# Feed-forward up projections by seven quarter products instead of eight, in fp32, with sums of weights on GpSimd

**Profiler page.** How to read it: one execution, slowest core, us unless ns; L and a number is a source line. 1 busy time by engine, 2 the same in 40 slices (tenths; PEclk the granted TensorE clock), 3 DMA queues, 4 the chain that set the end, 5 groups by cost and what they waited for, 6 DMA issues and landing times.

```text
span 2963.7 us, 34166 instructions
## 1 busy us (share of the span) xinstructions
PE 2523.2 (85%) x15247; PEld 1805.0 (61%) x15247; DVE 580.0 (20%) x1340; ACT 434.3 (15%) x893; POOL 151.2 (5%) x274
## 2 busy tenths in 40 slices
PE   6989887555656565567999999999999999999999
PEld 4667663111211211214888777888888886788888
DVE  3555532000000000001101433110020034232000
ACT  4343321000000000001000135010010012530000
POOL 0454310000000000000000000000000000000000
PEclk9989889878877877878999999999999999999999
DMA  7534449999999999999434343444453343444430
GB/s 245 150 101 129 122 141 415 426 427 427 427 428 427 428 427 428 427 428 375 162 108 170 128 145 140 142 142 139 151 174 126 124 168 120 151 142 142 149 128 36
DMA packets 209279, 686.44 MB, mean 232 GB/s; under 512 B 36684, under 2 KB 73965, under 8 KB 183533
## 3 DMA queue, kind: packets, MB, share of 16 engines
q1 hardware_dynamic: 204781, 683.74, 60.1%
q10 hardware_dynamic: 4352, 0.53, 0.1%
HBM read 680.04 MB, written 4.19 MB: 231 GB/s over the span
## 4 chain that ended last, share of the span: by engine, by line
PE 67%; DMA 26%; SPq 2%; DVE 2%; ACT 2%; issue 1%; ACTq 0%; DVEq 0%
PE bank L1717 22%; PE bank L1742 10%; DMA slab_ring_more<-in_moe_w_up 8%; PE bank L1843 8%; DMA slab_ring<-in_moe_w_up 7%; DMA slab_ring_more<-in_moe_w_down 6%; PE bank L381 5%; DMA slab_ring<-in_moe_w_down 5%; PE bank L1702 3%; PE bank L1766 3%; PE bank L1364 2%; PE bank L1786 2%; SPq L1271 1%; PE bank L410 1%; PE bank L1906 1%; PE bank L636 1%
## 5 line engine op out<-in xcount | busy, mean ns | idle before, releaser
L1717 PE MATMUL bank<-layer_uT,slab_ring 128*128 128x256 f32 x2560 | 553.2, 379 | 0.0
L1717 PEld LDWEIGHTS bank<-layer_uT,slab_ring 128*128 128x128 f32 x2560 | 486.4, 190 | 66.1
L1364 PE MATMUL bank<-slab_ring,chosen_xT 128*32 128x512 f32 x1248 | 198.3, 771 | 128.7 <-DMA slab_ring<-in_moe_w_up 71.5
L1742 PE MATMUL bank<-ffn_hidden,slab_ring 128*128 128x256 f32 x1408 | 304.5, 379 | 0.0
L1742 PEld LDWEIGHTS bank<-ffn_hidden,slab_ring 128*128 128x128 f32 x1408 | 267.5, 190 | 36.4
L1843 PE MATMUL bank<-layer_uT,slab_ring 128*128 128x256 f32 x1024 | 233.7, 382 | 0.0
L1364 PE MATMUL bank<-slab_ring_more,chosen_xT 128*32 128x512 f32 x800 | 136.9, 819 | 91.8 <-DMA slab_ring_more<-in_moe_w_up 48.5
L1843 PEld LDWEIGHTS bank<-layer_uT,slab_ring 128*128 128x128 f32 x1024 | 189.9, 190 | 31.2 <-issue 7.7
L1364 PEld LDWEIGHTS bank<-slab_ring,chosen_xT 128*32 128x32 f32 x1248 | 38.7, 126 | 278.3 <-DMA slab_ring<-in_moe_w_up 114.7
L1364 PEld LDWEIGHTS bank<-slab_ring_more,chosen_xT 128*32 128x32 f32 x800 | 25.5, 132 | 197.6 <-DMA slab_ring_more<-in_moe_w_up 80.6
L381 PE MATMUL bank<-uT,slab_ring 128*128 128x512 f32 (+1 forms) x384 | 142.6, 528 | 2.0 <-DVE gate_total L1089 2.0
(11 more groups left out here) (385 smaller groups left out, 2491.9 us busy)
## 6 DMA issues: line engine op xcount, KB each, us to landing
slab_ring<-in_w_up SPq DMA_DIRECT2D x44, 2048.0 KB, 8.0
slab_ring<-in_moe_w_up SPq DMA_DIRECT2D x39, 2048.0 KB, 46.5
slab_ring<-in_moe_w_gate SPq DMA_DIRECT2D x39, 2048.0 KB, 45.4
slab_ring<-in_moe_w_down SPq DMA_DIRECT2D x38, 2048.0 KB, 46.3
slab_ring<-in_w_in SPq DMA_DIRECT2D x28, 2048.0 KB, 7.9
slab_ring_more<-in_moe_w_down SPq DMA_DIRECT2D x26, 2048.0 KB, 46.6
slab_ring_more<-in_moe_w_gate SPq DMA_DIRECT2D x25, 2048.0 KB, 45.2
slab_ring_more<-in_moe_w_up SPq DMA_DIRECT2D x25, 2048.0 KB, 46.1
```

Source lines behind the costliest of these rows:

```text
L1364: ins = nc.tensor.matmul(out[32 * c:32 * c + 32, 0:cols], x, slot_of((q * EXPERT_SLABS + i) % NRE).rearrange("p (k n) -> p k n", k=2 if co ...
L1717: i = nc.tensor.matmul(bank[:, (j % 2) * T:(j % 2 + 1) * T], w[:, k * 512 + j * P:k * 512 + (j + 1) * P], x[:, k, :], start=(j % 2 == 0 an ...
L1742: i = nc.tensor.matmul(ps[4 + m // 2][:, (m % 2) * T:(m % 2 + 1) * T], w[:, (k - k0) * D + m * P:(k - k0) * D + (m + 1) * P], hid[:, k, :] ...
```

**Old kernel.**

| | before |
|---|---|
| median of 3 runs | 2964.99 us (2962.91 to 2965.58) |
| time of the profiled execution | 2965.53 us |
| its span in the profile | 2963.7 us |
| PE busy | 2523.2 us (85%) |
| PEld busy (weight loads, overlapping PE) | 1805.0 us (61%) |
| VectorE / ScalarE / GpSimd busy | 580.0 / 434.3 / 151.2 us |
| line 1717 in the chain that ended last | 22% of the span |

**Reference program.**

```python
def swiglu_ffn(h, w_up, w_down):
    gate, up = jnp.split(h @ w_up, 2, axis=-1)
    return (jax.nn.silu(gate) * up) @ w_down

def second_block(x, ...):
    for l in range(2):
        x = x + 0.5 * swiglu_ffn(rms_norm(x, g_ffn1[l]), w_up1[l], w_down1[l])
        ...
        x = x + 0.5 * swiglu_ffn(rms_norm(x, g_ffn2[l]), w_up2[l], w_down2[l])
    return x
```

**Patch.** A slab's weights are cut into four quarters (512 input features by 256 output features), the activations into four (512 features by 128 tokens). The Winograd form of the two-by-two product makes the result from seven quarter products in place of eight, with sums of weights S1 to S4 (GpSimd, per slab), sums of activations T1 to T4 (VectorE, once per projection) and additions to the results (in PSUM, on ScalarE and on VectorE). Slabs 1 to 10 of each of the four up projections are computed so. Sums and copies lie in tiles that are idle at that time. The semaphores of the counts are renamed and renumbered.

```diff
 def ffn(n):                                              # TensorE
     first_slab((0, 2)[n], "up_ps")
-    for s in range(1, banks // 2):
...
-        used(columns(uT, lambda b, s=s: (2 * s + b) % 4, "up_ps", before))
+    for s in range(1, UP):
+        w = take().rearrange("p (k n) -> p k n", k=KC)
+        S1, S2, S3, S4 = wsum[s % 2]
+        T1, T2, T3, T4 = xsum
+        X, Y, Z = (ps[3 * (s % 2) + i][:, 0:T] for i in range(3))
+
+        def product(out, a, x, start=False):
+            for j in range(2):
+                for k in range(4):
+                    i = nc.tensor.matmul(out[:, j * P:(j + 1) * P], a[:, k, j * P:(j + 1) * P], x[:, k, :],
+                                         start=(start and j == 0 and k == 0), stop=(k == 3), skip_group_check=True)
+            return i
+        ...
+        product(X, w[:, 0:4, 0:256], uT[:, 0:4, 0:P], start=True).then_inc(ly.next("up_ps"), 1)
+        product(Z, w[:, 4:8, 0:256], uT[:, 4:8, 0:P], start=True).then_inc(ly.next("up_ps"), 1)
+        if s == 1:
+            pe.wait_ge(ly.sem["xsums"], ly.value(l, "xsums", xsum_at(n, 2)))
+        pe.wait_ge(ly.sem["wsums"], ly.value(l, "wsums", wsum_at(n, s, 2)))
+        pe.wait_ge(ly.sem["up_copy"], ly.value(l, "up_copy", copied_at(n, s, C_P1)))
+        product(X, S2, T2).then_inc(ly.next("up_ps"), 1)
+        product(Y, S1, T1, start=True).then_inc(ly.next("up_ps"), 1)
+        if s == 1:
+            pe.wait_ge(ly.sem["xsums"], ly.value(l, "xsums", xsum_at(n, 4)))
+        pe.wait_ge(ly.sem["wsums"], ly.value(l, "wsums", wsum_at(n, s, 4)))
+        pe.wait_ge(ly.sem["up_copy"], ly.value(l, "up_copy", copied_at(n, s, C_U2)))
+        product(X, S3, T3).then_inc(ly.next("up_ps"), 1)
+        pe.wait_ge(ly.sem["up_copy"], ly.value(l, "up_copy", copied_at(n, s, C_P5)))
+        product(Y, S4, uT[:, 4:8, P:]).then_inc(ly.next("up_ps"), 1)
+        pe.wait_ge(ly.sem["joined"], ly.value(l, "joined", joined_at(n, s, J_22)))
+        used(product(X, w[:, 4:8, 256:512], T4))

 def ffn(n):                                              # ScalarE, after each of the first, third and fourth product
+            p1, u2, p5 = kept[s % 2]
+            copied(E_P1, p1, X)
+            copied(E_P6, u2, X)
+            gate_joined(0, 0, J_11)
+            copied(E_P5, p5, Y)
+            gate_joined(1, 1, J_22)
+            gate_joined(0, 1, J_12)

 def ffn(n):                                              # VectorE: out = src + own, then SiLU or the multiplication
+            joined(0, 0, J_11, E_P2, C_P1, Z, p1)
+            joined(1, 1, J_22, E_P7, C_P5, X, p5)
+            joined(0, 1, J_12, E_P3, C_U2, Y, u2)

+def gpsimd(pool):
+    for l in range(LAYERS):
+        for n in range(2):
+            for s in range(1, UP):
+                ...
+                pool.wait_ge(env.full[layer_slot(i)], full_at(l, i))
+                pool.wait_ge(env.slab_free, through(l, i - 2))
+                summed(nc.gpsimd.tensor_tensor(S1, A21, A22, ALU.add))
+                ...
+                summed(nc.gpsimd.tensor_tensor(S2, S1, A11, ALU.subtract))
+                summed(nc.gpsimd.tensor_tensor(S3, A11, A21, ALU.subtract))
+                ...
+                summed(nc.gpsimd.tensor_tensor(S4, A12, S2, ALU.subtract))
```

More of the change, by code:

```diff
@@ L1643, in second_block @@
         "l_self": 76, "lam_x": 1, "ug": 24, "gate_sc": 4, "down_ps": 6, "q_sc": 2, "nsq": 12, "nsum_ps": 3, "nred": 6, "nroot": 3, "xn": 24,
-        "up_ps": 22, "gate_act": 22, "hid": 22, "res": 12,
+        "up_ps": 122, "gate_act": 40, "hid": 44, "xsums": 8, "wsums": 80, "up_copy": 60, "joined": 60, "res": 12,
         "qk_ps": 4, "qk_sq": 8, "qk_sum_ps": 8, "qk_root": 8, "qk_norm": 8, "v_ps": 2, "v_out": 4,
@@ L1647, in second_block, with quarter, up_at, joined_at @@
         "lx_ps": 2, "xr0": 4, "xr": 4, "ra_ps": 3, "r": 4, "ix_ps": 3, "i": 4, "lg_ps": 2, "lgelu": 4, "g_ps": 4, "gate": 8,
-        "lam_y": 1, "lam": 1, "ix": 4, "lexp": 1, "ltanh": 1, "lsqrt": 1, "lru": 4,
+        "lam": 1, "ix": 4, "lru_act": 4, "lru": 4,
         "s_ps": 8, "s_masked": 8, "s_max": 8, "s_exp": 8, "p_norm": 8, "pT_ps": 16, "pT": 16, "o_ps": 8, "o_out": 8,
         "yl_ps": 2, "ml": 4, "ya_ps": 2, "m": 4, "wo_ps": 2})
+    wsum = [[buf[:, 4 * half:4 * half + 4, :] for buf in pair for half in range(2)] for pair in
+            ((qn, kn), (vtok[:].rearrange("p t (k n) -> p (t k) n", n=T), ig))]
+    xsum = [xr[:].rearrange("p k (h t) -> p (k h) t", h=2)[:, 4 * i:4 * i + 4, :] for i in range(4)]
+    kept = [[gl[:, 4 * par + i, :].rearrange("p (j t) -> p j t", j=2) for i in range(3)] for par in range(2)]
+    UP = 2 * FF // 512
+    E_P1, E_P2, E_P6, E_P5, E_P7, E_P3 = range(1, 7)
+    J_11, J_22, J_12 = range(1, 4)
+    C_P1, C_U2, C_P5 = range(1, 4)
+    def quarter(s, i, t):
+        c = 4 * s + 2 * i
+        return c < FC, hid[:, c % FC:c % FC + 2, t * P:(t + 1) * P]
+    def up_at(n, s, event):
+        return 61 * n + 1 + 6 * (s - 1) + event
+    def joined_at(n, s, event):
+        return 30 * n + 3 * (s - 1) + event
+    def copied_at(n, s, event):
+        return 30 * n + 3 * (s - 1) + event
+    def wsum_at(n, s, event):
+        return 40 * n + 4 * (s - 1) + event
+    def xsum_at(n, event):
+        return 4 * n + event
+    def gate_at(n, s):
+        return 20 * n + min(2 + 4 * s, 20)
+    def hid_at(n, s):
+        return 22 * n + (2 if s == 5 else 2 + 4 * (s - 5))
     def full_at(layer, i):
@@ L1723, in ffn @@
             def ffn(n):
-                banks = 2 * FC // 2
                 first_slab((0, 2)[n], "up_ps")
-                for s in range(1, banks // 2):
[L1727 to L1733, removed]
-                    used(columns(uT, lambda b, s=s: (2 * s + b) % 4, "up_ps", before))
+                for s in range(1, UP):
[9 more added lines that the diff above has]
+                        return i
+                    if s == 2:
+                        pe.wait_ge(ly.sem["gate_sc"], ly.value(l, "gate_sc", 2 * n + 2))
+                    elif s > 2:
+                        pe.wait_ge(ly.sem["joined"], ly.value(l, "joined", joined_at(n, s - 2, J_12)))
+                        if quarter(s - 2, 1, 0)[0]:
+                            pe.wait_ge(ly.sem["gate_act"], ly.value(l, "gate_act", gate_at(n, s - 2)))
+                        else:
+                            pe.wait_ge(ly.sem["hid"], ly.value(l, "hid", hid_at(n, s - 2)))
+                    product(X, w[:, 0:4, 0:256], uT[:, 0:4, 0:P], start=True).then_inc(ly.next("up_ps"), 1)
[15 more added lines that the diff above has]
+                    used(product(X, w[:, 4:8, 256:512], T4))
@@ L1735, in ffn @@
+                pe.wait_ge(ly.sem["hid"], ly.value(l, "hid", hid_at(n, UP - 2)))
                 k0 = 0
@@ L1738, in ffn @@
                     w = take()
-                    pe.wait_ge(ly.sem["hid"], ly.value(l, "hid", 11 * n + (k0 + nk - 1) // 2 + 1))
+                    pe.wait_ge(ly.sem["hid"], ly.value(l, "hid", hid_at(n, 5 + ((k0 + nk - 1) // 2 + 1) // 2)))
                     ends = k0 + nk == FC
@@ L1968, in ffn, with copied, gate_joined @@
             def ffn(n):
[L1969 to L1976, removed]
+                for b in range(2):
+                    act.wait_ge(ly.sem["gate_sc"], ly.value(l, "gate_sc", 2 * n + b + 1))
+                    nc.scalar.activation(hid[:, 2 * b:2 * b + 2, :], hid[:, 2 * b:2 * b + 2, :], ACT.Silu).then_inc(ly.next("gate_act"), 1)
+                for s in range(1, UP):
+                    X, Y = (two(ps[3 * (s % 2) + i][:, 0:T]) for i in range(2))
+                    def copied(event, dst, src):
+                        act.wait_ge(ly.sem["up_ps"], ly.value(l, "up_ps", up_at(n, s, event)))
+                        nc.scalar.activation(dst, src, ACT.Copy).then_inc(ly.next("up_copy"), 1)
+                    def gate_joined(i, t, event):
+                        gate, dst = quarter(s, i, t)
+                        if gate:
+                            act.wait_ge(ly.sem["joined"], ly.value(l, "joined", joined_at(n, s, event)))
+                            nc.scalar.activation(dst, dst, ACT.Silu).then_inc(ly.next("gate_act"), 1)
+                    p1, u2, p5 = kept[s % 2]
[5 more added lines that the diff above has]
+                    gate_joined(0, 1, J_12)
+                    gate, dst = quarter(s, 1, 0)
+                    if gate:
+                        act.wait_ge(env.slab_free, through(l, S_UP[n] + s))
+                        nc.scalar.activation(dst, X, ACT.Silu).then_inc(ly.next("gate_act"), 1)
             if l == 0:
@@ L1982, in scalar @@
             act.wait_ge(ly.sem["lam_x"], ly.value(l, "lam_x", 1))
-            nc.scalar.activation(lam[:, 2, :], lam[:, 1, :], ACT.Exp).then_inc(ly.next("lam_y"), 1)
+            nc.scalar.activation(lam[:, 2, :], lam[:, 1, :], ACT.Exp).then_inc(ly.next("lru_act"), 1)
             ffn(0)
@@ L2072, in decay_rates @@
                     i = nc.scalar.activation(la[:, n, :], r[:, n, :], ACT.Exp, scale=lam[:, 3, n:n + 1])
```

(77 more changed lines are left out.)

**Estimate beforehand.** The prediction took TensorE to bound the up projections: 0.9 us gained a slab less 0.2 us for joins, 28 us over forty slabs, less 1 us per projection, about 25 us. It forecast 2940 us, between 2924 and 2962.

**After the run.** About level: a run takes 0.29% less time than it did.

With the change the kernel takes 2956.55 us (median of 10 runs, 2952.46 to 2959.45) against 2965.20 us before (10 runs, 2962.91 to 2967.04): a ratio of 0.9971, 95% interval 0.9962 to 0.998. It is 8.65 us faster where 25 us were forecast. The profiled execution has a span of 2950.7 us, 13.0 us less than before.

A forecast was written before the change was run, and what follows sets the result against it.

The forecast's parts named there:

- TensorE as the limit, with the weights there early: Up projections: TensorE takes 553.2 us for 2560 records, 216 ns each, no idle before them, waiting on no transfer.
- A slab of 112 records at 115 ns plus 0.2 us for joins, 13.1 us in place of 13.8: Seven-product slabs on TensorE: 12.9 us plus 0.2 us for joins between products; 28 us gained over forty slabs.
- Time by columns alone, an eighth off: Up-projection slabs: if only columns counted, 13.8 us would become 12.1 us; set aside because half-wide records still load full weight blocks.
- 1 us per projection for the sums of activations: Ahead of each projection's first seven-product slab: a loss of 1 us for the sums of activations.
- A sum on GpSimd at 2.1 us, four in 8.5 us: Sums of weights per slab: 1.86 ns an element, 1024 elements each, below the slab's 12.9 us and started a slab ahead.
- The feared doubling on 128 partitions: GpSimd's sums, traced on 64 partitions: if doubled, four last 17 us, ending at about 3085 us; slower had chance 0.14.
- What is added elsewhere should stay hidden: GpSimd's sums, ScalarE's copies and VectorE's additions were to lie under TensorE's products, adding no time.

**Why the prediction was right in its direction and wrong in its size.**

The main cause of the small gain: GpSimd's sums of weights hold VectorE, and TensorE then waits for what VectorE owes it, in three of six waits by way of a ScalarE copy. The seven products by themselves gain 52 us, and about 43 us of that is lost again in six waits of TensorE (30.8 us) and in the stretches at half the clock behind them. With the sums cut to 8 elements of 1024 after the first two slabs (so that most of each sum is left out), and nothing else changed, the kernel took 2912.5 us against 2964.5 us before, and all six waits were gone.

TensorE as the limit, with the weights there early: right. No wait of TensorE for a transfer appears in the second block.

A slab of 112 records at 115 ns plus 0.2 us for joins, 13.1 us in place of 13.8: the mechanism was right, the term mis-sized. A slab takes 12.51 us, 111.7 ns a record, and the joins cost nothing. The price was read from a group of 32 records with other work before and behind it. There the first weight load begins together with the first record, at 50.31, and the 32 take 3.68 us; in the midst of the new slabs the load begins 0.11 us ahead of the record (1450.22 and 1450.33), and 32 take 3.57 us (1450.33 to 1453.90). Over forty slabs this step gives 52 us and not 28.

Time by columns alone, an eighth off: rightly set aside. It would give 12.1 us a slab, and 12.51 us were measured. Weight loads are now busy in all of a 20 us window, where they were busy 88% of the time before.

1 us per projection for the sums of activations: too much. With short sums on GpSimd each of the last three projections takes 14.7 us from its first slab to its first seven-product slab, as before.

A sum on GpSimd at 2.1 us, four in 8.5 us: 2.4 us and 9.5 us were measured, still below a slab. The feared doubling on 128 partitions did not occur.

"What is added elsewhere should stay hidden" is the step that failed. It compared the length of the sums with that of a slab, and looked for TensorE waiting on GpSimd; in the changed kernel that never happens. It put ScalarE's copies and VectorE's additions at well under 1 us each, and they are (0.38 and 0.42 us). It did not ask what else runs while GpSimd is busy. With sums under way, four of VectorE's multiplications by the norm's gains took 9.14 us instead of 1.13 us, and a chain instruction of 0.17 us took 2.3 us. Three times this fell on the norm ahead of a projection, when GpSimd gets its first work just as TensorE waits for VectorE (20.2 us of waits; with these sums held back until the norm was done the kernel took 2940.2 us). Three times it fell on the softplus chain and the scaling of the residual, placed between joins (10.6 us; with these moved behind the slabs it took 2941.0 us). With both moved, 2918.6 us.

That VectorE's instructions are held for the whole of a sum, and not merely slowed, is what the Trainium skill says in "SBUF — State Buffer", section "Who interferes with whom": the pair of ports that VectorE and GpSimd share is locked for a whole instruction, and the later one blocks. The trace agrees: 0.17 us became 2.27 or 2.28 us when the instruction began 0.1 us after a sum of 2.35 us. The same section of the Trainium skill leaves out of the lock a VectorE instruction with at most one input in SBUF, outside the two-port modes. The trace agrees with that too: the joins, with one input in PSUM, take 425 ns in the mean of 120, among them many under a running sum. An instruction with one tensor input that was held, the chain's TENSOR_SCALAR of 2.28 us, fits this only if it ran in a two-port mode, which no run here shows.

That the range of 2924 to 2962 us held the measured time is luck, for the two mistakes were of opposite sign. Without the hold the kernel took 2912.5 us, and the hold added to the forecast as it stood would give 2983 us (an estimate: 2940 + 43); both lie outside.

**What to carry to other kernels.**

Work given to an idle GpSimd has to be priced by what VectorE does in the same microseconds as well as by its own length: look for instructions of VectorE from SBUF that TensorE waits for. If there are any, start GpSimd's work behind them, or move them to where GpSimd has nothing to do; here two such moves of order turned 8.65 us into 45.9 us. And take the pace of a matmul from a long stretch without gaps, not from one short group.

**What the runs showed of the hardware.**

The hold does not depend on the size of the held instruction: 8 elements a partition waited as long as 256 (2.27 us beside gains of 9.14 / 4 = 2.29 us). It struck instructions with one tensor input (TENSOR_SCALAR) and with two (TENSOR_TENSOR) when all lay in SBUF. In the softplus chain of projection 1, whose instructions wait for one another, four of five in a row were held, 2.22 to 2.28 us each (1415.03 to 1424.38).

A wait of TensorE cost more than its length here: after 3.3 us without work in a slab the granted clock was 0.50 of full speed, and the next product's 16 records took 2.95 us (1445.03 to 1447.98) in place of 1.79 us. Behind waits of 0.6 and 0.8 us for late sums, with both moves made, it stayed at 1.00 (1949 to 1952 us, 1953.5 to 1958 us).

In fp32 with a 128x128 block of weights for each record, 128 columns go at 111.7 ns and 256 at 216 ns: even where weight loads filled all of the time, halving the columns nearly halved the record.
